# The first matrix of two feed-forward layers as seven products of quarters

## The edit

In `ffn_a` and `ffn_b` the input x is cut into quarters (4 of its 8 feature tiles by 256 of its 512 tokens) and each pair of weight columns (two tiles of 128 columns, 11 tiles apart) into four quarters of 4 tiles each. Seven products of quarters are made where eight were: products 1, 2 and 3 take weight quarters as loaded, products 4 to 7 take sums of weight quarters, and products 3, 5, 6, 7 take sums of x quarters. POOL makes the weight sums (four of 128x512 for each of the 22 column pairs of a layer), ACT and DVE split each of the seven into high and low (128x512 each), TensorE makes 12 products of 128x256 for each, ACT copies products 1 and 5 out of PSUM, and DVE and POOL add the seven into the four result quarters. ACT and DVE make the x sums and their parts while the outputs of the stage before are made. The norm's row is applied to the gate half only, and to the up half by scaling each output of the second matrix before it is added to the residual. One more slot for a loaded unit exists within these layers. The high and low parts of hidden features are made in pairs of tiles; those of the last eight pairs are made when the seventh products are done, as they lie where the x sums lay. The order of the hidden features in the second matrix follows the pairs. All tables that POOL loads now count on one semaphore.

```diff
--- before.py
+++ after.py
+FAST = ("ffn_a", "ffn_b")
+HALF = T // 2
+HPAIRS = HT // 2
+MIDDLE_TILES = [j + HPAIRS * (1 - i) for j in range(HPAIRS) for i in range(2)]
+SUM_SLOTS = 6
+EARLY_PAIRS = 3
...
-        for j in range(HT):
+        for j in range(HT if stage not in FAST else 0):
-            out.append(feature_units(down, layer, P * n, HT))
+            out.append(feature_units(down, layer, P * n, HT, MIDDLE_TILES if stage in FAST else None))
...
+def fast_units(stage):
+    matrix, layer = ("ffn_w_gate_up", FFNS.index(stage)) if stage in ("ffn_a", "ffn_b") else ("ffn_w_up_2", FFNS.index(stage) - 2)
+    columns = lambda p: tuple((FFN1 * (p % 2) + P * (p // 2 + HPAIRS * i), P) for i in range(2))
+    return [(matrix, layer, KT // 2 * half, KT // 2, columns(p), 2 * P) for p in range(2 * HPAIRS) for half in range(2)]
 def stage_units(stage):
-    return [u for units in stage_projections(stage) for u in units]
+    return (fast_units(stage) if stage in FAST else []) + [u for units in stage_projections(stage) for u in units]
+def fast_order():
+    together = [[(p, i) for p in range(2)] for i in (1, 5, 2)] + [[(p, i) for i in pair] for p in range(2) for pair in ((6, 3), (7, 4))]
+    return together + [[(p, i) for i in pair] for p in range(2, 2 * HPAIRS) for pair in ((1, 5), (6, 2), (7, 3), (4,))]
...
+    def quarters(self, k, p):
+        views = [k.raw_unit(u).rearrange("p (k c) -> p k c", k=4) for u in self.units_of(p)]
+        return [v[:, :, P * i:P * (i + 1)] for v in views for i in range(2)]
+    def input(self, k, i, n):
+        first, second = slice(0, HALF), slice(HALF, T)
+        if i in (5, 1):
+            return k.x_hi[:, n, second if i == 5 else first], k.x_lo[:, n, second if i == 5 else first]
+        if i in (2, 4):
+            return k.x_hi[:, n + 4, second if i == 4 else first], k.x_lo[:, n + 4, second if i == 4 else first]
+        at = {7: 0, 6: HALF, 3: 2 * HALF}[i]
+        return self.mix_hi[:, n, at:at + HALF], self.mix_lo[:, n, at:at + HALF]
...
+def act_split_part(k, e, w, s, part):
+    f, m = k.splits[s]
+    p, i = f.order[m + part]
+    source = wait_split_source(k, w, f, p, i)
+    wait_split_slot(k, w, s)
+    out = k.w_hi[s % SLOTS][:, T * part:T * (part + 1)].rearrange("p (k c) -> p k c", k=4)
+    e.activation(out, source, ACT.Copy).then_inc(k.S["weight_hi_ready"], 1)
...
+def dve_split_part(k, e, w, s, part):
+    f, m = k.splits[s]
+    p, i = f.order[m + part]
+    source = wait_split_source(k, w, f, p, i)
+    w.wait_ge(k.S["weight_hi_ready"], f.made(m + part))
+    hi, lo = (x[s % SLOTS][:, T * part:T * (part + 1)].rearrange("p (k c) -> p k c", k=4) for x in (k.w_hi, k.w_lo))
+    e.tensor_tensor(lo, source, hi.bitcast(F32), SUB).then_inc(k.S["weight_lo_ready"], 1)
...
+        if stage in FAST and n == KT - 3:
+            pool_sum(k, e, w, k.fast[stage], 0)
+            pool_sum(k, e, w, k.fast[stage], 1)
...
-        e.tensor_tensor(k.residual[:, n, :], k.residual[:, n, :], k.bank[p.bank][:, :], ADD).then_inc(k.S["bank_read"], 1)
-        if after in X_FROM:
+        if stage in FAST:
+            scaled = k.scale_rows[:, (ROW_OF[stage] + 1) % 2, :]
+            e.tensor_tensor(scaled, k.bank[p.bank][:, :], k.scale_rows[:, ROW_OF[stage] % 2, :], MUL).then_inc(k.S["middle_by_dve"], 1)
+            w.wait_ge(k.S["middle_by_dve"], k.fast[stage].by_dve(2 * HPAIRS - 1) + n + 1)
+            e.tensor_tensor(k.residual[:, n, :], k.residual[:, n, :], scaled, ADD).then_inc(k.S["bank_read"], 1)
+        else:
+            e.tensor_tensor(k.residual[:, n, :], k.residual[:, n, :], k.bank[p.bank][:, :], ADD).then_inc(k.S["bank_read"], 1)
+        if after in FAST:
+            w.wait_ge(k.S["bank_read"], p.evacuated)
+            dve_x_quarters(k, e, w, after, n)
+        elif after in X_FROM:
...
+def dve_x_quarters(k, e, w, stage, n):
+    f, m = k.fast[stage], n % 4
+    gain = lambda i: k.norm_gain[:, NORM_OF[stage], i:i + 1]
+    sums, parts, high = 16 * f.number, 12 * f.number, 16 * f.number
+    add = lambda out, x, i, y, op: e.scalar_tensor_tensor(out, x, gain(i), y, MUL, op).then_inc(k.S["mix_sums"], 1)
+    s1, s2, s4 = (f.x_sums[:, i, :] for i in (1, 2, 3))
+    def third_low(m):
+        w.wait_ge(k.S["mix_hi_ready"], high + 2 * m + 2)
+        e.tensor_tensor(f.mix_lo[:, m, 0:HALF], f.x_sums[:, m % 2, :], f.mix_hi[:, m, 0:HALF].bitcast(F32), SUB).then_inc(k.S["mix_lo_ready"], 1)
+    if 0 < n < 5:
+        third_low(n - 1)
+    if n < 4:
+        w.wait_ge(k.S["mix_hi_ready"], high + 2 * n + 1)
+        if n > 1:
+            w.wait_ge(k.S["mix_lo_ready"], parts + n - 1)
+        add(f.x_sums[:, n % 2, :], k.residual[:, n, FIRST], n, f.half_gained[:, m, :], SUB)
+        w.wait_ge(k.S["x_hi_ready"], X_FROM[stage] + n + 1)
+        e.scalar_tensor_tensor(k.x_lo[:, n, FIRST], k.residual[:, n, FIRST], gain(n), k.x_hi[:, n, FIRST].bitcast(F32),
+                               MUL, SUB).then_inc(k.S["x_lo_ready"], 1)
+        return
+    w.wait_ge(k.S["mix_lo_ready"], parts + 4 + 2 * m)
+    add(s1, k.residual[:, n, SECOND], n, f.half_gained[:, m, :], ADD)
+    w.wait_ge(k.S["mix_sums"], sums + 4 + 3 * m + 1)
+    add(s2, k.residual[:, m, FIRST], m, s1, SUB)
+    w.wait_ge(k.S["mix_sums"], sums + 4 + 3 * m + 2)
+    add(s4, k.residual[:, n, FIRST], n, s2, ADD)
+    w.wait_ge(k.S["mix_hi_ready"], high + 8 + 2 * m + 1)
+    e.tensor_tensor(k.x_lo[:, m, SECOND], s1, k.x_hi[:, m, SECOND].bitcast(F32), SUB).then_inc(k.S["mix_lo_ready"], 1)
+    w.wait_ge(k.S["x_hi_ready"], X_FROM[stage] + n + 1)
+    e.scalar_tensor_tensor(k.x_lo[:, n, :], k.residual[:, n, :], gain(n), k.x_hi[:, n, :].bitcast(F32), MUL, SUB).then_inc(k.S["x_lo_ready"], 1)
+    w.wait_ge(k.S["mix_hi_ready"], high + 8 + 2 * m + 2)
+    e.tensor_tensor(f.mix_lo[:, m, HALF:3 * HALF], f.x_sums[:, 2:4, :].rearrange("p i t -> p (i t)"),
+                    f.mix_hi[:, m, HALF:3 * HALF].bitcast(F32), SUB).then_inc(k.S["mix_lo_ready"], 1)
...
+COLUMN_BEHIND, ROW_BEHIND = 3, 6
+def pe_fast(k, e, w, stage):
+    f = k.fast[stage]
+    for m, (p, i) in enumerate(f.order):
+        semaphore, count = f.free(p, i)
+        w.wait_ge(k.S[semaphore], count)
+        w.wait_ge(k.S["weight_lo_ready"], f.made(m))
+        s, part = f.first + m // 2, m % 2
+        hi, lo = (x[s % SLOTS][:, T * part:T * (part + 1)].rearrange("p (k c) -> p k c", k=4) for x in (k.w_hi, k.w_lo))
+        out = f.out(k, p, i)
+        for n in range(4):
+            x_hi, x_lo = f.input(k, i, n)
+            ready, count = f.input_ready(i, n)
+            w.wait_ge(k.S[ready], count)
+            e.matmul(out, hi[:, n, :], x_hi, start=(n == 0), stop=False)
+            e.matmul(out, lo[:, n, :], x_hi, start=False, stop=False)
+            product = e.matmul(out, hi[:, n, :], x_lo, start=False, stop=(n == 3))
+        product.then_inc(k.S["units_used"], 1)
+        if m == COLUMN_BEHIND:
+            pe_column(k, e, w, stage)
+        if m == ROW_BEHIND:
+            pe_row(k, e, w, stage)
+    pe_outputs(k, e, w, stage)
...
+    def keep(p, i):
+        if i not in (1, 5):
+            return
+        w.wait_ge(k.S["units_used"], f.filled(p, i))
+        if p > 1 and i == 1:
+            w.wait_ge(k.S["bank_read"], max(f.read[p - 2, 2], f.read[p - 2, 6]))
+        if p > 1 and i == 5:
+            w.wait_ge(k.S["middle_by_dve"], f.by_dve(p - 2))
+            w.wait_ge(k.S["middle_by_pool"], f.by_pool(p - 2))
+        e.activation(f.kept(k, i, p), f.out(k, p, i), ACT.Copy).then_inc(k.S["snapped"], 1)
+    def open_gate(j):
+        w.wait_ge(k.S["middle_by_dve"], f.by_dve(2 * j, True))
+        w.wait_ge(k.S["middle_by_pool"], f.by_pool(2 * j, True))
+        w.wait_ge(k.S["combined"], f.summed(1, 6))
+        if j:
+            w.wait_ge(k.S["product"], middle + j)
+        e.activation(f.opened[:, :], f.gate[:, :], ACT.Silu).then_inc(k.S["opened"], 1)
+    def high(j):
+        w.wait_ge(k.S["product"], middle + j + 1)
+        e.activation(f.h_hi_pair(j), f.h[:, 2 * j:2 * j + 2, :], ACT.Copy).then_inc(k.S["h_hi_ready"], 1)
+    for m in range(len(f.order)):
+        s = f.first + m // 2 + 2
+        for product in f.filled_by(m - 1):
+            keep(*product)
+        if isinstance(k.splits[s], tuple):
+            act_split_part(k, e, w, s, m % 2)
+        elif m % 2 == 0:
+            act_split(k, e, w, s)
+        if m == COLUMN_BEHIND + 1:
+            act_column(k, e, w, stage)
+        if m == ROW_BEHIND + 1:
+            act_row(k, e, w, stage)
+        for j in range(HPAIRS):
+            if m == f.place[2 * j, 4] + 3:
+                open_gate(j)
+            if j < EARLY_PAIRS and m == f.place[2 * j + 1, 4] + 4:
+                high(j)
+    first = act_feature(k, e, w, k.projections[stage][0])
+    w.wait_ge(k.S["units_used"], f.used(f.place[2 * HPAIRS - 1, 3]))
+    w.wait_ge(k.S["weight_lo_ready"], f.made(len(f.order) - 1))
+    for j in range(EARLY_PAIRS, HPAIRS):
+        if j == EARLY_PAIRS + 3:
+            advance(first, 1)
```

(175 more changed lines are left out.)

296 lines of the change are left out of this document (239 added, 57 removed).

## What the kernel has to compute

```python
FFN_HIDDEN = ((8 * D_MODEL // 3 + 255) // 256) * 256      # 2816

def rmsnorm(x, g):
    xf = x.astype(jnp.float32)
    y = xf * lax.rsqrt(jnp.mean(xf * xf, axis=-1, keepdims=True) + RMS_EPS)
    return (y * g.astype(jnp.float32)).astype(x.dtype)

def swiglu(x, w_gate_up, w_down):
...
    return (jax.nn.silu(g) * u) @ w_down

def first_block(x, mix_norm, ffn_norm, ...):
...
    for layer in range(DEPTH):
        hn = rmsnorm(h, mix_norm[layer])
...
        h = h + swiglu(rmsnorm(h, ffn_norm[layer]), ffn_w_gate_up[layer], ffn_w_down[layer])
    return rmsnorm(h, final_norm)
```

## Baseline

| | |
|---|---|
| three runs, median | 2448.38 us |
| the profiled execution, its time | 2449.78 us |
| the profiled execution, its span | 2448.0 us |
| PE busy | 2390.1 us (98%), 11492 instructions |
| weight loads (PEld) busy | 1895.9 us (77%) |
| DVE busy | 1241.6 us (51%) |
| ACT busy | 862.4 us (35%) |
| POOL busy | 393.0 us (16%) |
| chain that ended last | PE 93%, DVE 3%, ACT 2%, POOL 1%, issue 1% |
| square sums on POOL (L528), 128x512 | 55 of them, mean 1462 ns |
| one-unit weight loads (512 KB) | 332 issues, 3.6 us to landing |

### One profiled run, no edit

The page is one execution under the profiler, slowest core; times in us unless marked ns, Lnnn a source line. Parts: engine busy times, 40 slices in busy tenths (PEclk is TensorE's granted clock), DMA queues, the critical chain, the costliest instruction groups (busy, mean ns, idle before and its releaser), DMA issues.

```text
span 2448.0 us, 28465 instructions
## 1 busy us (share of the span) xinstructions
PE 2390.1 (98%) x11492; PEld 1895.9 (77%) x11492; DVE 1241.6 (51%) x1928; ACT 862.4 (35%) x1366; POOL 393.0 (16%) x324
## 2 busy tenths in 40 slices
PE   8999999999998999999999899999999989999997
PEld 6888788888886667788888788888877768888886
DVE  5664544333346775433333555553347875555522
ACT  5332333232246664323232433222234553232221
POOL 1210011110014542111100311110012221111101
PEclk9999999999999999999999899999999999999998
DMA  4122232322341111222333132323331102323231
GB/s 150 55 86 69 61 95 94 96 88 93 95 149 49 48 40 52 95 95 90 97 99 95 56 95 86 97 91 95 97 94 56 49 18 86 104 88 101 91 94 66
DMA packets 59890, 205.37 MB, mean 84 GB/s; under 512 B 7952, under 2 KB 8208, under 8 KB 59504
## 3 DMA queue, kind: packets, MB, share of 16 engines
q1 hardware_dynamic: 57456, 193.37, 25.3%
q0 software_dynamic: 2304, 10.19, 1.3%
HBM read 201.44 MB, written 2.10 MB: 83 GB/s over the span
## 4 chain that ended last, share of the span: by engine, by line
PE 93%; DVE 3%; ACT 2%; POOL 1%; issue 1%; DMA 0%; POOLq 0%; DVEq 0%; SPq 0%; ACTq 0%
PE bank L410 26%; PE bank L412 25%; PE bank L411 25%; PE bank L1426 2%; PE bank L460 1%; PE bank L462 1%; PE bank L461 1%; POOL square_sum L528 1%; PE bank L1399 1%; PE bank L1389 1%; PE bank L816 1%; PE bank L2049 1%; PE bank L2065 1%; PE bank L2003 1%; PE bank L1408 1%
## 5 line engine op out<-in xcount | busy, mean ns | idle before, releaser
L410 PE MATMUL bank<-x_hi,weight_hi 128*128 128x512 f32 x1824 | 741.9, 407 | 12.9 <-DVE x_lo L659 9.0
L394 DVE TENSOR_TENSOR weight_lo<-weight_raw,weight_hi 128x1024 fp32r<-128x1024 f32 (+3 forms) x372 | 464.5, 1250 | 517.4 <-ACT weight_hi L386 517.1
L411 PE MATMUL bank<-x_hi,weight_lo 128*128 128x512 f32 x1824 | 725.1, 398 | 0.0
L412 PE MATMUL bank<-x_lo,weight_hi 128*128 128x512 f32 x1824 | 724.7, 397 | 0.0
L386 ACT ACTIVATE weight_hi<-weight_raw 128x1024 fp32r<-128x1024 f32 (+3 forms) x372 | 380.8, 1025 | 438.8 <-PE bank L412 396.1
L410 PEld LDWEIGHTS bank<-x_hi,weight_hi 128*128 128x128 f32 x1824 | 345.1, 189 | 116.3 <-issue 31.0
L412 PEld LDWEIGHTS bank<-x_lo,weight_hi 128*128 128x128 f32 x1824 | 344.9, 189 | 83.9
L411 PEld LDWEIGHTS bank<-x_hi,weight_lo 128*128 128x128 f32 x1824 | 345.7, 190 | 81.2 <-issue 3.1
L528 POOL TENSOR_TENSOR square_sum<-square_sum,square 128x512 f32<-128x512 f32 x55 | 80.4, 1462 | 635.6 <-ACT square L519 633.9
L1782 POOL TENSOR_SCALAR nsa_probs<-nsa_probs,nsa_stats 128x512 f32<-128x512 f32 (+2 forms) x64 | 80.9, 1276 | 121.3 <-DVE nsa_stats L1660 121.3
L1530 ACT ACTIVATE nsa_probs<-nsa_probs,nsa_stats 128x384 f32<-128x384 f32 (+3 forms) x128 | 70.5, 553 | 51.4 <-DVE nsa_stats L1641 50.7
(11 more groups left out here) (379 smaller groups left out, 3492.8 us busy)
## 6 DMA issues: line engine op xcount, KB each, us to landing
weight_raw<-in_weights SPq DMA_DIRECT2D x332, 512.0 KB, 3.6
weight_raw<-in_weights SPq DMA_DIRECT2D x32, 384.0 KB, 3.1
nsa_bias<-in_alibi POOLq DMA_DIRECT2D x8, 512.0 KB, 4.0
residual<-in_x SPq DMA_DIRECT2D x8, 256.0 KB, 5.8
cmp_w<-in_cmp_w POOLq DMA_DIRECT2D x1, 2048.0 KB, 7.8
out<-weight_raw SPq DMA_DIRECT2D x6, 256.0 KB, 2.1
weight_raw<-in_weights SPq DMA_DIRECT2D x4, 304.0 KB, 2.9
ret_decay<-in_ret_decay POOLq DMA_DIRECT2D x1, 1024.0 KB, 5.2
```

What stands on the lines that cost most here:

```text
L394: e.tensor_tensor(k.w_lo[u % SLOTS][:, 0:n * c], k.raw[:, u % SLOTS, 0:n * c], k.w_hi[u % SLOTS][:, 0:n * c].bitcast(F32), SUB).then_inc(k ...
L410: e.matmul(bank, hi[:, i, :], x_hi[at], start=(at == 0), stop=False)
L411: e.matmul(bank, lo[:, i, :], x_hi[at], start=False, stop=False)
L412: product = e.matmul(bank, hi[:, i, :], x_lo[at], start=False, stop=(at == p.tiles - 1))
```

## On the chip

New time over old: 1.0332, so slower.

The kernel became slower. Four runs of each gave 2530.38 us after and 2449.68 us before; the ratio is 1.0332, with a 95% interval of 1.0319 to 1.0345. In the profiled executions the span went from 2448.0 to 2526.7 us.

What follows compares the result with a forecast made beforehand. TensorE was taken as the bound: 25 us saved a layer, 50 for two, less about 11 for entry, exit and stalls, leaves 39. That gave 2,409 us, with 2,397 to 2,430 for 8 in 10.

Steps and rivals of the forecast that it cites:

- The products themselves: First matrix of each layer: 1848 products of 128x256 at 0.120 us, 222 us for 247, gaining 25 us a layer.
- The time that DVE needs: Inside the first matrix: DVE needs 8.3 us a column pair, over 9 with gaps, within the 10.1 of TensorE's products.
- strongest way to a slower kernel: First matrices: DVE and POOL hinder each other, 11.5 us a column pair for 10.1, kernel 2,468 us; slower 0.05.
- a tenth more load on POOL: POOL per column pair: square sums beside a busy DVE average 1.46 us, which would make its 7.8 us 8.8.
- The entry: Start of each layer: DVE has about 5.3 us of work per 5.6 of products; 2 to 4 us a layer with exit.

## Review

### Why the prediction was wrong

**The main cause.** Inside the two layers DVE and POOL excluded each other: a DVE instruction with two inputs in SBUF waited while POOL read SBUF, and POOL waited for it in turn, an instruction at a time. The change gave DVE seven splits (two SBUF inputs, 128x512) and POOL four sums (two SBUF inputs, 128x512) for each of 22 column pairs, and a split took 1.39 us where an instruction of its shape had taken 0.69 before. Those that ran with no POOL instruction beside them still took 0.68. DVE was busy for 222.79 of 225 us inside ffn_a, TensorE for 192.85. Each first matrix took 285 us where it had taken 249, which is 72 of the 79 us that the profiled span grew. With the sums left out and memsets in their place, which write to SBUF but don't read it, the splits beside a memset took 0.68 us, the first matrix 228.5 us, and the kernel 2417.5 us where the change took 2530.4 and the kernel before 2450.2.

**The products themselves: right.** The prediction counted 1848 products of 128x256 at 0.120 us, 222 us a layer in place of 247. With the memsets in place of the sums TensorE had no gap inside the layer (198.91 of 199 us busy from 345 to 544), and the first matrix of ffn_a took 228.5 us, 6.7 more than the 221.8 of its products. Halving the columns of a product, and loading weights for every 256 columns, cost next to nothing. The seven products for eight would have been worth 20.8 us in ffn_a even with the entry that they had. That kernel took 2417.5 us, inside the 2,397 to 2,430 us that were forecast, but it leaves out the sums.

**The time that DVE needs: the step that failed.** The prediction took the split at 0.69 us from a trace in which POOL was at work for 27 of 236 us, and got 8.3 us of DVE for a column pair, over 9 with gaps, against 10.1 of TensorE; from this it had DVE and POOL keep up, with some stalls. Seven splits at 1.39 are 9.8 us where 4.8 were counted. That alone makes 13 us a column pair before gaps are counted; 285.3 us less 7 of entry are 12.6 for each of 22 (instructions in the profile overlap a little, so the sum of means is slightly above). The amount of DVE's work was counted about rightly: with the memsets in place of the sums DVE was busy for 190.11 us in the first matrix of ffn_a, 8.6 a column pair, and with the sums for 275.85, 12.5 a column pair, for the same instructions. The difference is time that instructions spent waiting after their start. It named as its strongest way to a slower kernel that the two engines hinder each other, at 11.5 us a column pair and 2,468 us, and gave a slower kernel a chance of 5%. The mechanism was that one, and its size was put too low (12.6 us measured): if two-input DVE work and POOL's reads can't overlap, they have to be added, about 6.2 us of DVE (seven splits at 0.69, half a row scaling, half a low part and one addition) and 7.8 of POOL, 14 us a column pair as an upper bound, against the 10.1 available.

**What the trace of the kernel before had shown.** The square sums on POOL took 1.46 us in the mean, against 1.29 for the product of the same shape, and the prediction read this as a tenth more load on POOL. Their trace agrees with the exclusion, though no run tested these instructions by themselves: most took 1.29 to 1.34 us, and seven in a row from 1393 us on took 12.47 us together (1.78 each), with DVE's instructions of two SBUF inputs running among them. The other side stood there too: DVE's split of 128x1024 took 1.23 us alone and, but for one of 1.68, 1.42 to 1.52 us where it began while a square sum was running. POOL's product ran at 1.29 with nothing to meet: no DVE instruction ran beside any of the 88. A group of instructions that is always alone when it runs says nothing about what it costs beside others. With four more additions per hidden tile on POOL in the kernel before, its split of 128x1024 went from 1.23 to 1.98 us, and nothing was lost because DVE had slack.

**The amount of DVE's work isn't the cause, but it is near.** With the sums on DVE in place of POOL, DVE had 11.1 us of own work per column pair (8.3 and four sums at 0.68) and the kernel took 2463.6 us: 67 us faster than the change, and 0.55% slower than before (0.39% to 0.72%). One and the same sum costs DVE 0.68 us, and POOL 1.29 us plus what the two then wait for each other.

**The entry: the reason was partly right, the size too small.** The prediction expected a loss at the entry, from DVE's work on the x quarters, and allowed 2 to 4 us a layer for entry and exit. At the entry of ffn_a TensorE was idle for 4.08 us, and in the stretch from 324 to 330 us its granted clock was 0.52, the lower of its two levels (1.2 and 2.4 GHz), behind that idle time; products of 128x256 then followed every 0.21 us. Together that is some 7 us a layer: 49 products in the 13 us from 317 to 330, where 0.120 each would be 5.9. The last output of the stage before was there at 317.3 us, but DVE added it to the residual only at 323.4, as its program had the splits of POOL's first two sums ahead of it and POOL made these sums from 319.5 us on. With POOL's first two weight sums made one step earlier in its program (ahead of one of the additions in which POOL sums the squares for the norm) the idle time was 2.52 us and the kernel 5.9 us faster. The rest of the entry wasn't taken apart.

**What stays open.** The attention stage behind ffn_a, whose code the change hardly touches, took 4.8 us more (300.0 for 295.2 us). Its waits show one new idle time of 2.3 us, in a run of products that wait for no other engine, and behind the start of the stage a stretch of 40 us with a granted clock of 0.83 where it was 0.87 before. The kernel with the memsets has an idle time of 2.6 us at the same place and a clock of 0.79, and lost 8 us between the two first matrices. The cause is open.

The Trainium skill gives the rule: the page SBUF — State Buffer, section Who interferes with whom, calls the ports that VectorE (DVE) and GpSimd (POOL) share an exclusive lock, taken by a two-SBUF-input instruction against a GpSimd instruction that reads. The runs here agree in all three parts: two SBUF inputs beside reads, 1.39 us in the mean for 0.69; one PSUM input beside a read, unchanged at 0.41 for 128x256; two SBUF inputs beside a memset, unchanged at 0.68.

### What to carry to other kernels

Before moving work to an idle POOL, add up per loop step DVE's instructions with two SBUF inputs and POOL's instructions that read SBUF, at the durations they have alone: what matters is their sum, not each engine's own load. If the sum is near the step of the bound, think of the ways that stayed free here: one DVE operand in PSUM (0.41 us for 128x256 with and without POOL), work on ACT (0.62 us for 128x512 beside both, 0.63 before), or keeping the work on DVE, where a sum cost 0.68 us for POOL's 1.29. And a trace in which one engine is mostly idle can't give the price of the other's instructions once both are busy: look for the groups whose mean lies above their shortest, and ask what ran beside them.

### What the runs showed of the hardware that had not been expected

The turns can be read instruction by instruction: beside each other a DVE split takes 1.4 to 1.8 us and a POOL sum 1.74, each the rest of the other's duration and most or all of its own, and a split that meets a POOL product of 128x1024 takes 2.86 us. TensorE, in contrast, took new weights for each product of 128x256, at nearly twice the rate of before, without a gap: in the kernel with the memsets it was busy for 198.91 of 199 us inside the layer, with the products 0.120 us apart, as the 96 such products of the kernel before had been.
